# Expert loop: the next trip's gathered rows are turned before each block's down products

**Profile.** How to read it: one execution, slowest core, us unless ns; L and a number is a source line. 1 busy time by engine, 2 the same in 40 slices (tenths; PEclk the granted TensorE clock), 3 DMA queues, 4 the chain that set the end, 5 groups by cost and what they waited for, 6 DMA issues and landing times.

```text
span 4045.2 us, 33392 instructions
## 1 busy us (share of the span) xinstructions
PE 3587.1 (89%) x12783; PEld 2015.6 (50%) x12783; DVE 1237.5 (31%) x2193; ACT 743.2 (18%) x1290; POOL 139.7 (3%) x192
## 2 busy tenths in 40 slices
PE   5899788888797899987877899999998788999999
PEld 3365388884344777863433344444434233444444
DVE  3434356555576111112123002332012220123310
ACT  2221322221001111112242111110012311111100
POOL 0000000000010111111000000000000000000000
PEclk7857889999898999998976999999998769999999
DMA  5100000005773999982100111222211001122220
GB/s 188 63 0 33 30 1 1 1 1 187 270 275 123 308 355 350 356 297 95 55 21 0 63 63 62 72 74 78 75 55 42 21 0 63 68 75 65 83 78 37
DMA packets 232682, 413.24 MB, mean 102 GB/s; under 512 B 8177, under 2 KB 137757, under 8 KB 232429
## 3 DMA queue, kind: packets, MB, share of 16 engines
q1 hardware_dynamic: 204800, 314.59, 22.5%
q0 software_dynamic: 27232, 95.51, 6.5%
q10 hardware_dynamic: 525, 1.46, 0.1%
HBM read 386.34 MB, written 25.19 MB: 102 GB/s over the span
## 4 chain that ended last, share of the span: by engine, by line
PE 80%; DVE 8%; DMA 5%; issue 3%; ACT 3%; POOL 0%; ACTq 0%; POOLq 0%; DVEq 0%; SPq 0%
PE PS L431 44%; PE PS L1973 7%; PE PS L1449 5%; PE PS L935 3%; PE PS L1457 3%; DMA AR<-idx_rows 2%; PE PS L638 2%; PE PS L1657 1%; PE PS L657 1%; PE PS L401 1%; PE PS L964 1%; DMA AR<-hn_rows,AR 1%; PE PS L1860 1%; PE PS L1859 1%; DVE TMP L410 1%
## 5 line engine op out<-in xcount | busy, mean ns | idle before, releaser
L431 PE MATMUL PS<-HN,W 128*128 128x512 f32 x2880 | 1270.3, 603 | 65.6 <-DMA W<-in_w_branch_sb 24.5
L431 PEld LDWEIGHTS PS<-HN,W 128*128 128x128 f32 x2880 | 552.5, 193 | 773.4 <-issue 738.1
L431 PE MATMUL PS<-AR,W 128*128 128x512 f32 (+1 forms) x784 | 356.5, 609 | 20.6 <-DVE AR L1764 11.8
L1973 PE MATMUL PS<-AR,W 128*128 128x512 f32 x704 | 302.5, 592 | 0.0
L1449 PE MATMUL PS<-AR,W 128*128 128x128 f32 x2560 | 291.3, 276 | 8.0 <-DVE AR L1490 8.0
L1449 PEld LDWEIGHTS PS<-AR,W 128*128 128x128 f32 x2560 | 288.2, 192 | 11.4 <-issue 11.3
L431 PEld LDWEIGHTS PS<-AR,W 128*128 128x128 f32 (+1 forms) x784 | 150.2, 193 | 215.4 <-issue 215.4
L1973 PEld LDWEIGHTS PS<-AR,W 128*128 128x128 f32 x704 | 133.8, 190 | 168.4 <-issue 168.4
L1951 DVE TENSOR_SCALAR AR<-AR,VEC 128x512 f32<-128x512 f32 x88 | 42.9, 488 | 390.9 <-ACT AR L1931 390.9
L509 DVE TENSOR_TENSOR H<-H,TMP 128x512 f32<-128x512 f32 x40 | 27.7, 692 | 413.2 <-ACT TMP L494 413.2
L1931 ACT ACTIVATE AR<-PS 128x512 f32<-128x512 f32 x88 | 52.6, 598 | 534.2 <-PE PS L431 534.2
(11 more groups left out here) (445 smaller groups left out, 3710.3 us busy)
## 6 DMA issues: line engine op xcount, KB each, us to landing
W<-in_w_up SPq DMA_DIRECT2D x84, 1024.0 KB
W<-in_w_in SPq DMA_DIRECT2D x26, 2048.0 KB
AR<-in_w_ada POOLq DMA_DIRECT2D x24, 2048.0 KB, 8.8
W<-in_w_gate SPq DMA_DIRECT2D x40, 1024.0 KB
W<-in_w_down SPq DMA_DIRECT2D x40, 1024.0 KB
y_rows<-AR SPq DMA_DIRECT2D x40, 512.0 KB, 11.0
AR<-in_ada_w POOLq DMA_DIRECT2D x8, 2048.0 KB, 8.4
W<-in_w_down SPq DMA_DIRECT2D x8, 2048.0 KB
```

The lines of the kernel that those rows point to most:

```text
L431: mm = pe.matmul(o, l, r, start=(i == 0), stop=(i == len(products) - 1))
L1973: mm = pe.matmul(PS[g % 4][:, :], w[:, k - k0, m * P:(m + 1) * P], FF[:, k, :], start=(k == 0), stop=(k == FT - 1))
```

**Starting point.**

| what | value |
|---|---|
| median of three runs | 4050.49 us |
| span of the profiled execution | 4045.2 us |
| TensorE matmul, busy | 3587.1 us (89%) |
| VectorE, busy | 1237.5 us (31%) |
| ScalarE, busy | 743.2 us (18%) |
| GpSimd, busy | 139.7 us (3%) |
| up products of the expert loop (L1449), busy | 291.3 us |
| down products of the expert loop (L1457), busy | 140.6 us |

**Task.**

```python
for grp in range(N_GROUPS):
    sl = slice(grp * EXPERTS_PER_GROUP, (grp + 1) * EXPERTS_PER_GROUP)
    hg = jnp.einsum("td,edf->tef", ht, w_gate[sl].astype(jnp.float32))
    hu = jnp.einsum("td,edf->tef", ht, w_up[sl].astype(jnp.float32))
    act = jax.nn.silu(hg) * hu * combine[:, sl, None]
    y = y + jnp.einsum("tef,efd->td", act, w_down[sl].astype(jnp.float32))
```

**Modification.** TensorE's transposes of the first trip stand ahead of the loop. Within a trip the order becomes: up 0, up 1, then for each block its transposes for the next trip and its down products. The last trip is written out behind the loop, without transposes. The up products of block 0 now wait for three of the four evictions of the trip before, those of block 1 for all four. No other engine's code is changed.

```diff
             pe.sem_inc(moe_xt, XT_CREDIT)
             pe.sem_inc(moe_down, DOWN_CREDIT)
             pe.wait_ge(table_ready, 1)
-            with pe.Fori(0, MOE_TRIPS) as i:
-                for j in range(2):
-                    pe.wait_ge(gathered[j], i * 16 + 16)
-                    for c in range(KC):
-                        mm = pe.transpose(PS[2 * j + c // 4][:, (c % 4) * P:(c % 4 + 1) * P], XG[:, j, c * P:(c + 1) * P], ident)
-                    mm.then_inc(moe_xt, 1)
-                for j in range(2):
-                    arrived(pe, MOE_AT + j, (i, MOE_BLOCKS))
-                    pe.wait_ge(moe_xc, i * 4 + (2 * j + 2))
-                    pe.wait_ge(moe_yb, i * 4 + YB_CREDIT)
-                    ups, _ = expert_slots(j)
-                    for x, bank in ((0, 4 + j), (1, 2 * j)):
-                        for f in range(2):
-                            fs = slice(f * P, (f + 1) * P)
-                            for k in range(KC):
-                                mm = pe.matmul(PS[bank][:, fs], ups[x][:, k, fs], XT[:, j, k, :], start=(k == 0), stop=(k == KC - 1))
-                        mm.then_inc(moe_up, 1)
+
+            def turn(j, when):
+                pe.wait_ge(gathered[j], when)
+                for c in range(KC):
+                    mm = pe.transpose(PS[2 * j + c // 4][:, (c % 4) * P:(c % 4 + 1) * P], XG[:, j, c * P:(c + 1) * P], ident)
+                mm.then_inc(moe_xt, 1)
+
+            def up(i, j):
+                arrived(pe, MOE_AT + j, (i, MOE_BLOCKS))
+                pe.wait_ge(moe_xc, i * 4 + (2 * j + 2))
+                pe.wait_ge(moe_yb, i * 4 + (YB_CREDIT - 1 + j))
+                ups, _ = expert_slots(j)
+                for x, bank in ((0, 4 + j), (1, 2 * j)):
+                    for f in range(2):
+                        fs = slice(f * P, (f + 1) * P)
+                        for k in range(KC):
+                            mm = pe.matmul(PS[bank][:, fs], ups[x][:, k, fs], XT[:, j, k, :], start=(k == 0), stop=(k == KC - 1))
+                    mm.then_inc(moe_up, 1)
+
+            def down(i, j):
+                _, weights = expert_slots(j)
+                pe.wait_ge(moe_act, i * 2 + (j + 1 + ACT_CREDIT))
+                for hf in range(2):
+                    for f in range(2):
+                        mm = pe.matmul(PS[6 - 2 * j + hf][:, :], ACTT[:, j, f, :], weights[:, f, hf * 512:(hf + 1) * 512],
+                                       start=(f == 0), stop=(f == 1))
+                    mm.then_inc(moe_down, 1)
+
+            turn(0, 16)
+            turn(1, 16)
+            with pe.Fori(0, MOE_TRIPS - 1) as i:
+                up(i, 0)
+                up(i, 1)
                 arrived(pe, MOE_AT + 2, (i, MOE_BLOCKS))
                 for j in range(2):
-                    _, down = expert_slots(j)
                     pe.wait_ge(moe_act, i * 2 + (j + 1 + ACT_CREDIT))
-                    for hf in range(2):
-                        for f in range(2):
-                            mm = pe.matmul(PS[6 - 2 * j + hf][:, :], ACTT[:, j, f, :], down[:, f, hf * 512:(hf + 1) * 512],
-                                           start=(f == 0), stop=(f == 1))
-                        mm.then_inc(moe_down, 1)
+                    turn(j, i * 16 + 32)
+                    down(i, j)
+            up(MOE_TRIPS - 1, 0)
+            up(MOE_TRIPS - 1, 1)
+            arrived(pe, MOE_AT + 2, (MOE_TRIPS - 1, MOE_BLOCKS))
+            for j in range(2):
+                down(MOE_TRIPS - 1, j)
 
             pe.wait_ge(moe_yb, MOE_SLOTS * 2 + YB_CREDIT)
             for t in range(NT):
```

**Estimate beforehand.** The prediction took TensorE as close to full in the expert loop (379.62 of 390.00 us busy). Copy waits of 11.2 us plus 1 us for late gathers gave 12, of which it took 9: 4041 us, from 4026 to 4056.

**Effect.** New time over old: 0.9957, so close to no change.

The changed kernel takes 4027.07 us (median of 11 runs, 4021.16 to 4045.76); the kernel before takes 4049.47 us beside it (11 runs, 4035.93 to 4070.71). The ratio is 0.9957 with a 95% interval from 0.9940 to 0.9974: about 17 us off, between 11 and 24. The profiled spans are 4025.4 us and 4045.2 us.

What follows compares the result with a forecast made beforehand.

Steps and rivals of the forecast that it cites:

- The wait for the copies: Expert loop, first up product: TensorE's 0.59 us wait for VectorE's copies should go, 19 times, 11.2 us.
- The prediction's own terms: Steady trip of 23.75 us: up products 14.55 us, down products 7.03, transposes 1.91, one wait 0.59.
- The gathered rows: Expert loop: block 1's turn comes about 3.5 us later after block 0's, so late gathers of 0.8 us go, another 1 us.
- The sum of the chain in the prediction: GpSimd's chain: index load 6.75 us, issue 0.98, second load 7.25, gather 7.18, together 22.2 us, with a whole trip available.
- The memory traffic: Expert loop: a 23.17 us trip needs 361 GB/s against 352 at DMA share 1.03; late weights may eat part of the gain.
- its 12 us: Expert loop: full gain before the memory allowance, 11.2 us from the copy waits plus 1 us from late gathers.
- TensorE's work stays the same: Expert loop: moving the transposes ahead of the previous trip's down products leaves TensorE's work unchanged.
- the loosened wait on the evictions: Up products' new wait on YB's third eviction ends under the last down products: 597 ns against about 1.8 us.
- The prediction's 9 us: Whole kernel: gain finally taken, 9 us of the 12, with the rest held back for memory traffic.

**Why the prediction had the direction right and the gain too small.**

**The outcome.** The forecast was 4041 us, 9 us off, from 4026 to 4056; the changed kernel took 4027.07 us, at the very edge of that range. The change took about 17 us off (ratio 0.9957, from 0.9940 to 0.9974). The main cause is that TensorE no longer stops in the expert loop: a steady trip went from 23.75 to 22.91 us, and the loop, from its first up product to its last down product, from 474.24 to 457.85 us. The change does this by two things at once: the copies of turned rows run under the down products, and block 1's turn comes later behind block 0's, so that its next rows have landed in time. Two runs, told below with the gathered rows, show that the second is needed. That the first is needed too is read from the trace before, where 14 of the loop's 19 stops were for copies; no run has the rows early and full copies in the old order.

**The wait for the copies: right in kind, too small in size.** The forecast was that the wait of 0.59 us for VectorE's copies of turned rows would go, 19 times, for 11.2 us. It went: the trace before has 14 such waits, 8.0 us, and in the other five trips TensorE waited for late rows instead, 3.8 us; both kinds are gone. But a stop costs more than the idle time that the trace shows: the trip lost 0.84 us. The starts show where. The 16 transposes and the wait took 2.50 us from start to start (1638.49 to 1640.99); after, the same transposes take 1.74 us (twice 0.87). The up products behind the stop took 14.39 us (1640.99 to 1655.38), and now take 14.29 (1632.46 to 1646.75). So about 0.75 us went from the turns and 0.10 us from the products behind them. This isn't due to the new order: in the old order, with the copies cut to a quarter and the index loads issued together, a trip took 22.96 us, 0.79 less than 23.75. In these traces the records of TensorE overlap by about 0.17 us where it doesn't stop (a record of 1.04 us is followed by the next start after 0.87), so 0.17 us of the stop is hidden in the last record ahead of it. The prediction's own terms show the overlap: 14.55, 7.03, 1.91 and 0.59 make 24.08 us, and the trip it read takes 23.75. The Trainium skill, Perfetto Trace Analysis, section Tensor Engine Instruction (MATMUL, LD_WEIGHTS), says that the end of a TensorE instruction in the profile is estimated from its size, not observed. The overlaps of 0.17 us here are in line with that. The term for the stops should have been 19 times 0.84, or 16 us.

**The gathered rows: a second bound, taken for a side effect.** The prediction counted 1 us for the few late gathers, as block 1's turn comes later behind block 0's. The few late gathers are indeed gone, but without that later turn nearly the whole gain is lost. Once block 0's rows have been turned, GpSimd loads block 0's next row numbers and issues its gather, and only then loads block 1's row numbers and issues block 1's gather. In the old order with only the copies shortened, TensorE stopped for copies no more but waited for block 1's rows in nine trips, 14.3 us, and the kernel took 4052.83 us, as much as before. In one of these trips the chain took 24.4 us from the end of block 0's turn to block 1's next turn, where a trip without stops leaves 22.95. With both turns together between the two blocks' down products, no wait for copies was left, but waits for rows came in 16 trips, and the kernel took 4053.59 us. The change puts block 0's down products (3.44 us) between the two turns, so the chain has 22.91 + 3.44 = 26.35 us, and no gather is late. It needs them: in the trace of the change the chain took 21.8 to 25.2 us, in about two of three trips more than 22.91.

The sum of the chain in the prediction, 22.2 us, came from four parts and left out the gaps between them: 0.64 us from a turn's end to the first issue, and nearly 0.8 us behind the landing of each index load, 2.2 us in all. It also took one trip for all, where before the change the chain took 20.4 to 24.7 us. At the pace before, 23.75 us, it just about fitted, with the rows late in five trips; at the pace to come it would not have. By the prediction's sum the rows would have been in time without the later turn, which is wrong; it was partly luck that this change brought the later turn along.

**The memory traffic: a fear that did not come true.** The prediction took 3 of its 12 us back because the DMA share already stood at 1.03. The traffic went up from 352 to 366 GB/s with the share at 1.04, and TensorE waited for no weights in the loop. Two trips after the change have up products of 14.79 and 14.59 us in place of 14.45, half a microsecond in all, with no wait shown; why stays open. A share near 1.0 was no wall here.

**The rest.** That TensorE's work stays the same and that the loosened wait on the evictions ends in time both held: no wait for evictions is in the trace. With the turns put back behind the down products, and the rest of the change kept, the kernel took 4049.82 us (ratio 0.9992), so the rotated loop and the written-out last trip bring nothing. The prediction's 9 us became about 17 for two reasons: the stop was mis-sized by 0.25 us a trip (5 us in 19 trips), and 3 us were held back for memory that cost nothing. What is left between the loop's 16.4 us and the 17 lies within the spread of the runs.

**What to carry to other kernels.**

When a wait on the bounding engine goes, work out which chain comes next at the new, shorter pace, with the gaps between its parts: here it just about fitted into the old trip, and removing the wait alone gained nothing (4052.83 us). Price a stop of TensorE by the distance between starts with and without it, not by the idle time shown. Where two steps of a loop each free a buffer for a chain that runs one after the other on another engine, setting them apart is worth as much as shortening the chain: issuing both index loads at once, or putting 3.44 us of products between the two turns, each took the gathers off the path.

**What the runs showed of the hardware.**

A stop of TensorE cost about 0.2 us beyond what the profile shows of it: 0.59 us shown for copies cost 0.84, and 0.75 us shown for block 1's activation cost 0.97. A wait for gathered rows says the same: in the old order with short copies, a wait of 1.50 us made a trip of 24.67 us where the trips without a wait took 22.91, so it cost 1.76.

The index load moves 0.5 KB and takes 5 to 9 us in the steady loop: 6.66 and 7.45 us in one chain beside weight loads at some 350 GB/s. Much of that goes with the traffic: in the kernel before, the median was 6.3 us from 1395 to 1785 us, where the DMA share was 1.03, and the same load issued at 1331.76, with the share at 0.51 over the next 3 us, landed after 2.7 us. The Trainium skill, DMA: Bandwidth & Descriptors, section Anatomy of one DMA — SWDGE (gpsimd) path, gives a DMA a fixed cost of about 2.0 us. The measured 2.7 us comes near that figure and the 6.3 us is about three times it; the measurement decides.

The DMA share in the loop was 1.03 before the change, but the rate could still rise from 352 to 366 GB/s, at a share of 1.04.
